# Zero products on TensorE in the waits between sublayers of a two-block transformer

### What is the reference?

```python
for l in range(DEPTH):                       # first block
    ...
    hn = _modulate(_rms_norm(h, norm_g[l, 0]), sh1, sc1)
    h = h + 0.5 * g1[:, None, :] * _swiglu(hn, ffn1_w_in[l], ffn1_w_out[l])
    hn = _modulate(_rms_norm(h, norm_g[l, 1]), sh2, sc2)
    z = hn @ w_in[l]
    ...
    h = h + g2[:, None, :] * (mixed @ w_out[l])
    hn = _modulate(_rms_norm(h, norm_g[l, 2]), sh3, sc3)
    h = h + 0.5 * g3[:, None, :] * _swiglu(hn, ffn2_w_in[l], ffn2_w_out[l])
for l in range(DEPTH):                       # second block
    gn = norm_gains[l]
    h = rms_norm(x, gn[0])
    x = x + 0.5 * rms_norm(swiglu(h, w_ffn1_gate[l], w_ffn1_up[l], w_ffn1_down[l]), gn[1])
    h = rms_norm(x, gn[2])
    proj = h @ w_in[l]
    ...
    x = x + rms_norm(mixed @ w_out[l], gn[3])
    h = rms_norm(x, gn[4])
    x = x + 0.5 * rms_norm(swiglu(h, w_ffn2_gate[l], w_ffn2_up[l], w_ffn2_down[l]), gn[5])
```

### What does the change do?

`keep(count)` issues count products of a zero operand, 128 x 128 by 128 x 512 in bf16, into bank 0 of PSUM; each starts and stops its own group, so the next product there overwrites it. Ten of them are issued ahead of the first transposes of every sublayer but n = 0, and forty in a mixer between the transposes of the two halves. In an ffn the zero products that clear the four banks of the accumulator, behind the last transposes, are issued three times each, twelve in place of four. The values computed stay the same.

```diff
+            def keep(count):
+
+                for _ in range(count):
+                    pe.matmul(ps[:, 0, :], zerow[:, 0:P], zerow[:, :], start=True, stop=True, skip_group_check=True)
+
             def ffn(L, n, j, k0):
...
+                keep(10 if n else 0)
                 turn_x(n, 0, 0)
                 turn_x(n, 0, 1)
                 split_ready(L, k0)
...
                 gate_up(k0 + 1, 0, 1, True).then_inc(gu_ready, 1)
                 turn_x(n, 1, 1)
-                for b in range(4):
+                for b in [b for b in range(4) for _ in range(3)]:
                     pe.matmul(ps[:, ACC + b, :], zerow[:, 0:P], zerow[:, :], start=True, stop=True,
                               skip_group_check=True)
                 gate_up(k0, 1, 0, True).then_inc(unit_used, 1)
...
             def mix(L, n, j, k0):
                 m = n + 1 if n < 5 else 0
+                keep(10)
                 for a in range(2):
                     for f in range(2):
                         turn_x(n, a, f)
+                    keep(40 if a == 0 else 0)
```

### What did one profiled run look like?

How to read it: one execution, slowest core, us unless ns; L and a number is a source line. 1 busy time by engine, 2 the same in 40 slices (tenths; PEclk the granted TensorE clock), 3 DMA queues, 4 the chain that set the end, 5 groups by cost and what they waited for, 6 DMA issues and landing times.

```text
span 2705.5 us, 31254 instructions
## 1 busy us (share of the span) xinstructions
PE 2277.7 (84%) x11492; PEld 1910.3 (71%) x11492; DVE 1654.4 (61%) x1919; ACT 1084.8 (40%) x1250; POOL 262.9 (10%) x296
## 2 busy tenths in 40 slices
PE   1999672899899875589999979589999997958998
PEld 0887661688688674378878779577877877957787
DVE  6786665577677665565565557456556554745655
ACT  1444333343344343344434444344443444434443
POOL 1000592000000087000000000000000000000000
PEclk9999775899899886699999989789999998978999
DMA  6785441487487443345555543235555554323553
GB/s 232 280 310 195 134 139 56 149 294 254 135 304 268 132 140 111 109 158 188 182 171 186 171 125 125 63 125 178 188 162 172 188 168 125 125 63 125 165 188 112
DMA packets 321185, 452.72 MB, mean 167 GB/s; under 512 B 32470, under 2 KB 269896, under 8 KB 320072
## 3 DMA queue, kind: packets, MB, share of 16 engines
q1 hardware_dynamic: 314224, 439.43, 49.7%
q0 software_dynamic: 2816, 9.51, 1.0%
q10 hardware_dynamic: 4056, 2.58, 0.4%
HBM read 450.43 MB, written 1.05 MB: 167 GB/s over the span
## 4 chain that ended last, share of the span: by engine, by line
PE 72%; DVE 13%; POOL 8%; ACT 4%; issue 2%; ACTq 1%; DMA 0%; DVEq 0%; POOLq 0%; SPq 0%
PE ps L531 18%; PE ps L532 18%; PE ps L533 18%; POOL arena L1947 4%; POOL arena L1948 4%; PE ps L524 3%; PE ps L525 3%; PE ps L526 3%; PE ps L603 1%; DVE wlo L1404 1%; PE ps L803 1%; PE ps L580 1%; PE ps L561 1%; DVE arena L1353 1%; DVE sq L1431 1%
## 5 line engine op out<-in xcount | busy, mean ns | idle before, releaser
L1404 DVE TENSOR_TENSOR wlo<-raw,whi 128x2048 fp32r<-128x2048 f32 x348 | 794.1, 2285 | 437.5 <-ACT whi L965 437.4
L965 ACT ACTIVATE whi<-raw 128x2048 fp32r<-128x2048 f32 x346 | 659.5, 1909 | 290.1 <-PE ps L533 264.4
L531 PE MATMUL ps<-whi,xl 128*128 128x512 f32 x1600 | 660.1, 413 | 34.4 <-DVE xl L1648 15.1
L532 PE MATMUL ps<-wlo,xh 128*128 128x512 f32 x1600 | 636.6, 398 | 0.0
L533 PE MATMUL ps<-whi,xh 128*128 128x512 f32 x1600 | 635.8, 397 | 0.0
L531 PEld LDWEIGHTS ps<-whi,xl 128*128 128x128 f32 x1600 | 309.5, 193 | 110.9 <-DVE xl L1648 18.2
L533 PEld LDWEIGHTS ps<-whi,xh 128*128 128x128 f32 x1600 | 308.5, 193 | 68.2
L532 PEld LDWEIGHTS ps<-wlo,xh 128*128 128x128 f32 x1600 | 309.3, 193 | 66.9 <-issue 5.8
L524 PE MATMUL ps<-xl,whi 128*128 128x256 f32 x896 | 265.4, 296 | 22.7 <-DVE wlo L1404 21.1
L525 PE MATMUL ps<-xh,wlo 128*128 128x256 f32 x896 | 261.2, 292 | 0.0
L526 PE MATMUL ps<-xh,whi 128*128 128x256 f32 x896 | 260.8, 291 | 0.0
(11 more groups left out here) (323 smaller groups left out, 2411.8 us busy)
## 6 DMA issues: line engine op xcount, KB each, us to landing
raw<-in_ffn_w_in_dram SPq DMA_DIRECT2D x176, 512.0 KB
arena<-in_ada_w_dram SPq DMA_DIRECT2D x128, 512.0 KB, 5.5
raw<-in_w_in_dram SPq DMA_DIRECT2D x54, 1024.0 KB
raw<-in_ffn_w_out_dram SPq DMA_DIRECT2D x44, 1024.0 KB
raw<-in_w_ffn_gate_dram SPq DMA_DIRECT2D x88, 512.0 KB
raw<-in_w_ffn_up_dram SPq DMA_DIRECT2D x88, 512.0 KB
raw<-in_w_ffn_down_dram SPq DMA_DIRECT2D x44, 1024.0 KB
raw<-in_w_out_dram SPq DMA_DIRECT2D x16, 1024.0 KB
```

Source lines behind the costliest of these rows:

```text
L531: pe.matmul(o, al, wh, start=start, stop=False, **kw)
L532: pe.matmul(o, ah, wl, start=False, stop=False, **kw)
L965: act.activation(whi[:, k % 3, :], raw[:, k % 3, :], ACT.Copy).then_inc(hi_done, 1)
L1404: tt(a[0], a[1], a[2].bitcast(F32), ALU.subtract).then_inc(lo_done, 1)
```

### How fast was the old version?

| | before |
|---|---|
| median of 3 runs | 2706.48 us |
| the profiled execution's own time | 2707.37 us |
| its span | 2705.5 us |
| PE busy | 2277.7 us (84%) |
| DVE busy | 1654.4 us (61%) |
| ACT busy | 1084.8 us (40%) |
| PE in the chain that ended last | 72% of the span |
| PE idle ahead of transposes (L580), for DVE L1469 | 61.2 us, 12 times |
| PE idle ahead of transposes (L580), for DVE L1466 | 52.0 us, 19 times |
| mean granted TensorE clock | 0.908 |

### What happened to the run time?

New time over old: 1.0017, so close to no change.

| | before | after |
|---|---|---|
| median of 19 runs each | 2705.21 us | 2710.65 us |
| lowest to highest | 2703.89 to 2708.28 | 2707.39 to 2712.22 |
| span of the profiled execution | 2705.5 us | 2708.9 us |
| PE busy | 2277.7 us | 2327.2 us |
| mean granted TensorE clock | 0.908 | 0.926 |

The medians differ by 5.4 us. The ratio is 1.0017, with a 95% interval of 1.001 to 1.0024, which is 2.7 to 6.5 us more. PE is busier and its clock is higher, and still the kernel is slower.

A forecast was written before the change was run, and what follows sets the result against it. The prediction took PE to set the time: it waits for DVE and ACT at twelve sublayer starts and is busy without a gap inside ffns. 2706.5 - 13 + 14 + 1.6 - 1.5 gave about 2707.5 us, range 2697 to 2716.

The forecast's parts named there:

- the likeliest case: Whole kernel: time within 0.2% of before, chance 0.45, against 0.25 for faster and 0.30 for slower by over 0.2%.
- The ffns lose 14 us by the eight more products: Behind each ffn's last transposes: eight zero products ahead of ready gate_up products add 1.7 us in each of eight, 14 us.
- The first ten delay the two ffns whose gap is 0.58 us, by 0.8 us each, and speed three others by 0.5 us each: Ahead of the ffns' first transposes: 1.6 us more in two ffns after mixers, 1.5 us less in three others.
- Full clock at the first transposes of an ffn does not last through its second wait: Second wait of ffns: the rival, clock held full, saves 1.5 us in each of seven, 2697 us; faster had chance 0.25.
- Each mixer gains 3.2 us, 13 us in all: Wait ahead of the second transposes in four mixers: work resumes at full clock, 3.2 us less each, 13 us less.
- Forty products begun at half clock: Mixers' wait ahead of the second transposes: forty products started at half clock overrun the gap by about 1 us.
- A clock that stays at half under zero products: Mixers' wait: rival, 40 products take 17 us, 6.5 us over the gap in each; slower by over 0.2% had chance 0.30.

### Why was the prediction right, and which of its terms were off?

The forecast was 2707.5 us, within 2697 to 2716, the likeliest case being no difference over 0.2%; it was built on two large terms that cancel, a gain in the mixers and a loss in the ffns. Measured were 2710.65 us against 2705.21 us, ratio 1.0017 (1.001 to 1.0024). The time lies in the range. The likeliest case was met only just, since the interval reaches past 0.2%: the kernel became clearly slower, by 5.4 us where the terms summed to 1. That the forecast time is off by only 3.2 us is in part luck, as it started from a median of 3 runs, 1.3 us above the later median of 19. (Sublayers are n = 0 to 11; 1, 4, 7 and 10 are mixers, the others ffns.)

The main cause of the measured outcome is the eight more zero products behind the last transposes of each ffn. They stand between products whose operands are ready, so their length goes onto the path: from the last transposes to the next product an ffn takes 1.7 us more in the trace (in n = 2 1.11 us before, 2.84 us after), 13.8 us in eight ffns. Alone they made the kernel 10.9 us slower; issued ahead of the second transposes, where seven of the eight ffns wait, with all else of the change kept, they took the kernel to 2693.5 us, 17.2 us under the change. This outweighs what the mixers gained, 10.2 us in the trace after the change.

**The ffns lose 14 us by the eight more products.** Right: 13.8 us in the trace, and 10.9 us (7.3 to 15.1) in the time of the kernel that has them alone.

**The first ten delay the two ffns whose gap is 0.58 us, by 0.8 us each, and speed three others by 0.5 us each.** Right in sum, and small. The first transposes of n = 2 and n = 5 came 1.4 us later, counted from the end of the sublayer before, of which 0.6 us was left at the second ones; the second transposes of n = 3 and n = 9 came 0.4 and 0.6 us earlier, and those of n = 6, 8 and 11 did not move. With these ten products as the only change, the kernel took 2707.05 us, not to be told from before.

**Full clock at the first transposes of an ffn does not last through its second wait; if it did, the kernel would take 2697 us.** It did not last: with the whole change, and with the ten products of the ffns alone, the four transposes behind that wait took 1.11 or 1.12 us, their length at half clock, in all seven ffns. But the time at half clock behind that wait changed. Between the second and the last transposes n = 2 took 6.00 us (4.94 before) and n = 6 5.39 us (4.61 before), n = 9 4.78 us (5.29 before): 1.3 us more that no term held. Such a shift needs no edit in the ffn itself: with only the forty products of the mixers added, n = 5 took 6.03 us there (4.71 before).

**Each mixer gains 3.2 us, 13 us in all.** This is the term that missed. In the trace after the change the mixers gained 10.2 us, of which 8.0 us lie between the end of the sublayer before and the 73rd product. The forty products did fit the gap at full clock, as forecast, but in three of four mixers the clock fell where the work resumes, as the granted clock shows (0.50 against 1.00): for 6.8 us in n = 10, where the first product took 0.55 us as before, for 3.4 us in n = 7 and for 3.4 us in n = 1. With the products of the mixers alone it fell there in none of the four; that kernel gained 11.6 us up to the 73rd products and 12.4 us in its time, 3.1 us a mixer, which is the size forecast. So the mechanism was right, and the forecast left out that the clock can fall behind the forty products even when they fit. Forty products begun at half clock were forecast to overrun the gap by about 1 us; they delayed the second transposes by at most 0.3 us.

The idle time left behind the forty products does not by itself decide whether the clock falls. Four kernels with forty products were traced, sixteen mixers in all. Where 2.0 us was left (n = 7 and n = 10 of the whole change) it fell both times; where 0.81 us was left it fell in two of six mixers (n = 1 of the whole change, n = 4 with the eight products moved); in the other eight, where 0 to 1.27 us was left and the clock had already been at half just before or under the forty products, it fell in none. Ahead of the first transposes the same 2.55 us of idle time behind the ten products was followed by full clock in n = 7 and n = 10 of the whole change and by half clock in n = 7 with the mixers' products alone. What decides it stays open.

**A clock that stays at half under zero products would cost 6.5 us in each mixer.** Did not happen: with only the forty products of the mixers added they began at half clock at n = 10, took 9.99 us, and the clock was full at their end. The Trainium skill says in the page "TensorE: Matmul & The Clock Gate", section "Part 1: The HAM clock gate", that the throttled state is the default and that activity releases it. The traces agree that products of zeros release it: in n = 1 of the same kernel nothing but zero products ran while the clock was at 0.50 (270 to 272 us), and it was at 1.00 from 274 to 276 us.

The parts measured alone (the mixers' products, the eight more of each ffn, the ten of each ffn) sum to -12.4 + 10.9 + 1.9 = +0.4 us, against +5.4 us for the whole. The intervals are about 4 us wide to either side for the first two and under 3 us for the third, so the sums don't contradict each other. Part of the difference is seen in the traces, the mixers' 8.0 us up to the 73rd product with the whole change against 11.6 us alone. Whether the clock falls at these places in every execution stays open, since one execution of each was profiled.

### What carries over to other kernels?

Work that only keeps TensorE busy pays only inside a wait, and only if the work behind the wait is on the path: here ten and forty products in the mixers' waits gave 12.4 us, and eight a sublayer between ready products took 10.9 us away. Read off, for every place, whether idle time stands ahead of the next instruction, and size the filler to leave little of it: behind 2.0 us left the clock fell in both mixers that had it, behind 1.27 us or less in two of fourteen. A higher mean clock (0.926 against 0.908) and a busier PE are no gain in themselves: take the parts of such a change apart and time each.

### What did the runs show of the hardware that was not expected?

The same filler with the same idle time behind it can be followed by either clock. Forty products at full clock (8.80 us) with 0.81 us idle behind them were followed by full clock in four mixers and by a stretch of 3.4 us at 0.50 in two; with 2.0 us idle the clock fell in both. Where the clock had been at half just before or under the forty products (9.6 to 10.5 us), it was full and stayed full behind them in all eight mixers, with up to 1.27 us idle. So an earlier fall went with none at the place that matters; that it prevents one is not shown. And one kernel's executions spread more than a change of this size is worth: with the ten products of the ffns alone ten runs went from 2702.84 to 2709.47 us, where the median moved by 1.9 us.
